# Modulation panels taken in pairs, and weight panels in a ring of five and six homes, in a decoder layer on eight cores

**Profile.** One profiled execution on the slowest core, in us unless ns is written; L12 is line 12 of the kernel. 1 busy time (PEld: TensorE's weight loads), 2 busy tenths in 40 slices (PEclk: granted clock), 3 DMA queues, 4 the chain that ended last, 5 costly groups with the idle time before them and its releaser, 6 DMA issues.

```text
span 1937.9 us, 30431 instructions; the slowest of 8 cores (1919.5 to 1937.9 us)
## 1 busy us (share of the span) xinstructions
PE 1850.9 (96%) x12428; PEld 1154.9 (60%) x12428; DVE 484.8 (25%) x1019; ACT 320.2 (17%) x579; POOL 128.1 (7%) x189
## 2 busy tenths in 40 slices
PE   3597999999999999899999999999999999999997
PEld 1354665566666666566666666666666666666664
DVE  0401631242111111245401102221012310110346
ACT  4333111411111111114510110000100001001121
POOL 0100011000000000100000000000000000000000
PEclk8798999999999999999999999999999999999998
DMA  9999673556666666984165664443342444434604
GB/s 246 156 149 164 121 131 70 98 118 116 114 119 116 110 109 110 173 218 77 31 123 101 107 108 88 74 79 66 66 74 52 83 79 76 74 66 75 123 1 185
DMA packets 54552, 205.66 MB, mean 106 GB/s; under 512 B 3664, under 2 KB 6224, under 8 KB 53904
## 3 DMA queue, kind: packets, MB, share of 16 engines
q0 software_dynamic: 45824, 174.07, 51.4%
q1 hardware_dynamic: 8160, 29.27, 4.4%
q10 hardware_dynamic: 432, 0.37, 0.1%
HBM read 367.92 MB, written 9.84 MB: 195 GB/s over the span
## 4 chain that ended last, share of the span: by engine, by line
PE 91%; DMA 7%; DVE 1%; issue 1%; ACT 0%; POOL 0%; DVEq 0%; SPq 0%; ACTq 0%; POOLq 0%
PE PS L297 83%; DMA ring<-w_ada 4%; PE PS L487 3%; PE PS L381 2%; DMA ring<-w_out 1%; PE PS L316 1%; DMA R<-xT 1%; DMA ring<-w_in 1%; PE PS L332 1%; DVE R L1344 0%; PE PS L559 0%; PE PS L360 0%; PE PS L503 0%; DVE SCR L1268 0%; POOL ring L1375 0%
## 5 line engine op out<-in xcount | busy, mean ns | idle before, releaser
L297 PE MATMUL PS<-R,ring 128*128 128x363 bf16 (+2 forms) x9664 | 1505.6, 318 | 0.8 <-ACT R L867 0.8
L297 PEld LDWEIGHTS PS<-R,ring 128*128 128x128 bf16 x9664 | 942.6, 98 | 547.3 <-issue 9.2
L1293 DVE TENSOR_TENSOR R<-PS,MISC 128x363 bf16<-128x363 f32 (+1 forms) x132 | 70.8, 536 | 572.7 <-PE PS L297 572.7
L880 ACT ACTIVATE MISC<-PS 128x363 f32<-128x363 f32 (+1 forms) x132 | 62.2, 473 | 662.5 <-PE PS L297 662.5
L1216 DVE TENSOR_TENSOR R<-PS,R 128x363 f32<-128x363 f32 (+1 forms) x96 | 51.3, 534 | 289.5 <-PE PS L297 288.9
L297 PE MATMUL PS<-R 128*128 128x363 bf16 (+1 forms) x768 | 121.2, 318 | 0.0
L1240 DVE SCALAR_TENSOR_TENSOR R<-PS,modT,R 128x363 f32<-128x363 f32 x128 | 76.3, 596 | 155.9 <-PE PS L297 148.0
L297 PEld LDWEIGHTS PS<-R 128*128 128x128 bf16 x768 | 75.1, 98 | 43.3
L822 ACT ACTIVATE R<-PS 128x363 f32<-128x363 f32 (+1 forms) x96 | 45.5, 474 | 307.8 <-PE PS L297 297.9
L1375 POOL DMA_DIRECT2D ring<-w_fi x44 | 31.4, 714 | 608.8 <-PE PS L297 482.0
L1375 POOL DMA_DIRECT2D ring<-w_ada x48 | 34.8, 724 | 527.9 <-PE PS L297 274.2
(11 more groups left out here) (139 smaller groups left out, 677.9 us busy)
## 6 DMA issues: line engine op xcount, KB each, us to landing
ring<-w_ada POOLq DMA_DIRECT2D x48, 1024.0 KB, 10.2
ring<-w_fi POOLq DMA_DIRECT2D x44, 1024.0 KB, 8.0
ring<-w_in POOLq DMA_DIRECT2D x33, 1024.0 KB, 10.0
R<-xT SPq DMA_DIRECT2D x4, 2180.0 KB, 22.7
R<-xT SPq DMA_DIRECT2D x8, 1088.0 KB, 44.0
ring<-w_pab POOLq DMA_DIRECT2D x16, 512.0 KB, 10.8
ring<-w_fo POOLq DMA_DIRECT2D x8, 1024.0 KB, 7.9
ring<-w_fm POOLq DMA_DIRECT2D x8, 768.0 KB, 7.6
```

What stands on the lines that cost most here:

```text
L297: ins = pe.matmul(PS[:, b, 0:n], lhsT=pan[:, k, i * 128:(i + 1) * 128], rhs=rhs[:, k, o0:o0 + n], start=k == 0, stop=k == nk - 1)
L880: act.activation(out=K.sg[:, j % 2, o0:o0 + n], in_=PS[:, K.bank_of[("gate", j, t)], 0:n], func=AF.Silu).then_inc(*K.evA.done(("gate", j, t)))
L1293: dve.tensor_tensor(out=K.actb[:, slot, o0:o0 + n], in0=PS[:, K.bank_of[("up", j, t)], 0:n], in1=K.sg[:, j % 2, o0:o0 + n], op=ALU.mult).t ...
```

**Starting point.**

- time, median of 3 runs: 1940.0 us (1937.74 to 1970.66)
- the profiled execution: 1939.41 us; span of the profile 1937.9 us (slowest core)
- spans of the eight cores: 1919.5 to 1937.9 us
- busy share PE / PEld / DVE / ACT / POOL: 96 / 60 / 25 / 17 / 7 %
- chain that ended last: PE 91 %, DMA 7 %, DVE 1 %, issue 1 %
- software DMA queue: 174.07 MB, 51.4 % of the 16 engines' span
- issue to landing, median: w_in (1024 KB) 10.0 us, w_ada (1024 KB) 10.2 us, w_out into the ring (1024 KB) 30.3 us

**Task.**

```python
mod = (silu(c) @ w_ada + b_ada).reshape(n, 6, 1, 2048)     # w_ada: 2048 x 12288
sh_m, sc_m, gt_m, sh_f, sc_f, gt_f = [mod[:, i] for i in range(6)]
h = rms(x, g_mix) * (1 + sc_m) + sh_m
b_gate, c_gate, hc, u, v, ga, gb = split(h @ w_in)         # 4 x 2048 prompt, 128 x 4 sample rows
ya = b_gate * conv3(c_gate * hc)
v = rms(gelu(v), g_v)
yb = gelu(u) * (causal(w_sg) mixes v within chunks of 128 + b_sg)
merged = sigmoid(ga) * (ya @ w_pa) + sigmoid(gb) * (yb @ w_pb)
x = x + gt_m * (merged @ w_out)
h2 = rms(x, g_ffn) * (1 + sc_f) + sh_f
gate, up = split(h2 @ w_ffn_in)                            # 2 x 5632
x = x + gt_f * ((silu(gate) * up) @ w_ffn_out)
y = rms(x, g_final)
```

**Modification.** The 32 later w_ada panels are taken as 16 pairs. A pair's row pass puts both panels into one PSUM bank, two groups of 32 partitions for each, and one column pass with a selection matrix of 34 columns serves both. The ticks stand at other panels (16 instead of 32, none in the last merge step). Panels still go through four homes up to the end of v. From the first u panel on the home that was used longest ago is taken: of five homes (the four and SCR), from the merge's third step on of six (MISC too), and from w_out on of the four again.

```diff
 def panel_list():
-            ticks[(what, i)] = list(range(ada[0], ada[0] + n))
+            ticks[(what, i)] = (ada[0], ada[0] + 1)
             panels.extend(("w_ada", p) for p in ticks[(what, i)])
-            ada[0] += n
+            ada[0] += 2
     for i in range(5, 12):
-        add("w_in", i, 1 if 6 <= i <= 10 else 0)
+        add("w_in", i, 1 if i in (6, 8, 10) else 0)
     for i in range(12, 16):
         add("w_in", i)
     for i in range(16, 20):
-        add("w_in", i, 1 if i > 16 else 0)
+        add("w_in", i, 1 if i in (17, 19) else 0)
     for pp in range(8):
-        add("w_in", 20 + 2 * pp, 1)
+        add("w_in", 20 + 2 * pp, 1 if pp < 7 else 0)
         add("w_pab", 2 * pp)
-        add("w_in", 21 + 2 * pp, 1)
+        add("w_in", 21 + 2 * pp)
         add("w_pab", 2 * pp + 1)
...
-            add("w_fi", j + 1, 1 if b == 0 else 0)
+            add("w_fi", j + 1, 1 if j in (2, 6, 10, 14) else 0)
...
-    slots += [i % NSLOT for i in range(len(panels) - early)]
+    to_v = panels.index(("w_in", 12)) - early
+    slots += [(i if i < to_v else i + 1) % NSLOT for i in range(panels.index(("w_in", 16)) - early)]
+
+    used = {n: max(i for i, slot in enumerate(slots) if slot == n) for n in range(NSLOT)}
+    for i in range(len(slots), len(panels)):
+        if panels[i] == ("w_in", 16):
+            used[SCR_SLOT] = -1
+        if panels[i] == ("w_in", 24):
+            used[MISC_SLOT] = -1
+        if panels[i] == ("w_out", 0):
+            del used[SCR_SLOT], used[MISC_SLOT]
+        n = min(used, key=lambda n: used[n])
+        used[n] = i
+        slots.append(n)

 # TensorE
+    def pair_rows(pair):
+        panels = [next_panel("w_ada", p) for p in pair]
+        for s, nm in reader6:
+            pe.wait_ge(*s.after(nm))
+        for q in range(8):
+            for g in range(4):
+                k = 2 * q + g % 2
+                ins = pe.matmul(PS[32 * g:32 * g + 32, 6, 0:256], lhsT=K.csilT[:, k, :], rhs=panels[g // 2][1][:, k, :], start=q == 0,
+                                stop=q == 7)
+        ins.then_inc(*K.full.done(("ada", pair)))
+        reader6[:] = [(K.modt, pair)]
+        for i, _ in panels:
+            K.panel_end[i] = ("ada", pair)
+
+    def pair_columns(pair):
+        pe.wait_ge(*K.modt.after(pair))
+        for s, nm in reader7:
+            pe.wait_ge(*s.after(nm))
+        for c in range(2):
+            ins = pe.matmul(PS[:, 7, 64 * c:64 * c + 2 * NR], lhsT=K.mt[:, ROWS.index(pair) % 2, 128 * c:128 * c + 128],
+                            rhs=K.cpa[:, SEL2:SEL2 + 2 * NR], start=True, stop=True)
+        ins.then_inc(*K.full.done(("mod", pair)))
+        reader7[:] = [(K.modv, pair)]
     def tick(what, i):
-        for p in K.ticks.get((what, i), ()):
+        pair = K.ticks.get((what, i))
+        if pair:
             flush()
-            ada_rows(p)
-            pend.append(lambda p=p: ada_columns(p))
+            pair_rows(pair)
+            pend.append(lambda: pair_columns(pair))

 # VectorE, for each pair
+        if 24 <= p < 40:
+            k = p - 24
+            dve.tensor_tensor(out=K.modT[:, 48 + k:50 + k, :], in0=cols[:, :, 0, :], in1=..., op=ALU.add)
+            for q in range(2):
+                ins = dve.tensor_scalar(out=K.modT[:, 64 + k + q, :], in0=cols[:, q, 1, :], ...)
...
 # GpSimd
             if before:
                 pool.wait_ge(*K.full.after(K.panel_end[before[-1]]))
+            elif K.slots[i] == SCR_SLOT:
+                pool.wait_ge(*K.full.after(("ada", BIAS[-1])))
+            elif K.slots[i] == MISC_SLOT:
+                pool.wait_ge(*K.dved.after(("yb", 7, 2)))
```

More of the change, by code:

```diff
@@ L27 @@
 NSLOT = 4
+SCR_SLOT, MISC_SLOT = 4, 5
 NBANK = 6
@@ L36 @@
 BIAS = [("bias", no) for no in range(4)]
-ROWS = list(range(16)) + BIAS + list(range(16, 48))
-G_MIX, G_FFN, G_FIN, B_ADA, W_CONV, HMASK, SEL, CPA = 0, 16, 32, 48, 144, 168, 169, 186
+ROWS = list(range(16)) + BIAS + [(p, p + 1) for p in range(16, 48, 2)]
+G_MIX, G_FFN, G_FIN, B_ADA, W_CONV, HMASK, SEL, SEL2, CPA = 0, 16, 32, 48, 144, 168, 169, 186, 220
 W_SG, W_4, CPW = 0, 1024, 1056
@@ L83 @@
     "xt0", "xt1", "xt2", "xt3", "xr0", "xr1", "xr2", "xr3", "xr4", "xr5", "xr6", "xr7", "o_cv", "o_sg", "o_y",
-    "ring0", "ring1", "ring2", "ring3", "first0", "first1", "first2", "wo4", "wo5", "wo6", "wo7", "fl4", "fl5", "fl6", "fl7",
+    "ring0", "ring1", "ring2", "ring3", "ring4", "ring5", "first0", "first1", "first2", "wo4", "wo5", "wo6", "wo7", "fl4", "fl5", "fl6", "fl7",
 ]
@@ L140, in __init__ @@
         self.first = [V(MISC, 0, BF16, [KC, 256]), V(SCR, 0, BF16, [KC, 256]), V(X, 0, BF16, [KC, 256])]
+        self.slot_home = [self.ring[:, n, :] for n in range(NSLOT)] + [V(SCR, 0, BF16, [4096]), V(MISC, 0, BF16, [4096])]
         self.shT = V(SCR, 8192, BF16, [KC, 32])
@@ L191, in __init__ @@
         self.xrs = [sigs["xr%d" % i] for i in range(8)]
-        self.rings = [sigs["ring%d" % i] for i in range(NSLOT)]
+        self.rings = [sigs["ring%d" % i] for i in range(NSLOT + 2)]
         self.firsts = [sigs["first0"], sigs["first1"], sigs["first2"]]
@@ L202, in panel_view @@
         n = 128 * 256 // 16 if self.panels[i][0] == "w_pab" else 3072 if self.panels[i][0] == "w_fm" else 4096
-        return self.ring[:, self.slots[i], 0:n].rearrange("p (k n) -> p k n", n=256)
+        return self.slot_home[self.slots[i]][:, 0:n].rearrange("p (k n) -> p k n", n=256)
     def samples(self, ap):
@@ L651, in tick @@
     def tick(what, i):
-        for p in K.ticks.get((what, i), ()):
-            rows(p)
+        pair = K.ticks.get((what, i))
+        if pair:
+            rows(pair)
     act.dma_start(out=K.cpb.rearrange("p k r -> p (k r)"), in_=K.I["cpb"][:, :]).then_inc(*K.p["p_b"].done("b", 16))
@@ L881, in silu @@
             *K.evA.done(("gate", j, t)))
-    act.wait_ge(*K.modv.after(39))
+    act.wait_ge(*K.modv.after((38, 39)))
     for m in range(KC):
@@ L949, in columns, with pair_columns @@
             dve.tensor_copy(out=K.shT[:, i:i + 2, 0:NR], in_=K.modT[:, i:i + 2, :]).then_inc(*K.dved.done(("sh", p - 8)))
[L950 to L955, removed]
+    def pair_columns(pair):
+        p = pair[0]
+        dve.wait_ge(*K.full.after(("mod", pair)))
+        cols = PS[:, 7, 0:128].rearrange("p (c r) -> p c r", r=64)[:, :, 0:2 * NR].rearrange("p c (q r) -> p q c r", r=NR)
+        if 24 <= p < 40:
+            k = p - 24
+            dve.tensor_tensor(out=K.modT[:, 48 + k:50 + k, :], in0=cols[:, :, 0, :],
+                              in1=K.cpa[:, B_ADA + 48 + k:B_ADA + 50 + k].unsqueeze(2).broadcast_to([128, 2, NR]), op=ALU.add)
+            for q in range(2):
+                ins = dve.tensor_scalar(out=K.modT[:, 64 + k + q, :], in0=cols[:, q, 1, :], scalar1=K.b1[:, 16 + k + q:17 + k + q],
+                                        scalar2=K.cpa[:, G_FFN + k + q:G_FFN + k + q + 1], op0=ALU.add, op1=ALU.mult)
+            ins.then_inc(*K.modv.done(pair))
@@ L956, in columns @@
         else:
             i = 32 + 2 * (p - 16) if p < 24 else 80 + 2 * (p - 40)
-            dve.tensor_tensor(out=K.modT[:, i:i + 2, :], in0=PS[:, 7, 0:64].rearrange("p (c r) -> p c r", r=32)[:, :, 0:NR],
-                              in1=K.cpa[:, B_ADA + i:B_ADA + i + 2].unsqueeze(2).broadcast_to([128, 2, NR]),
-                              op=ALU.add).then_inc(*K.modv.done(p))
+            dve.tensor_tensor(out=K.modT[:, i:i + 4, :].rearrange("p (q c) r -> p q c r", c=2), in0=cols,
+                              in1=K.cpa[:, B_ADA + i:B_ADA + i + 4].rearrange("p (q c) -> p q c", c=2).unsqueeze(3).broadcast_to(
+                                  [128, 2, 2, NR]), op=ALU.add).then_inc(*K.modv.done(pair))
@@ L962, in tick @@
     def tick(what, i):
-        for p in K.ticks.get((what, i), ()):
-            pend.append(p)
+        pair = K.ticks.get((what, i))
+        if pair:
+            pend.append(pair)
     pend = []
     def flush():
-        for p in pend:
-            columns(p)
+        for pair in pend:
+            pair_columns(pair)
         del pend[:]
@@ L1294, in up @@
                           op=ALU.mult).then_inc(*K.evD.done(("up", j, t)))
-    dve.wait_ge(*K.modv.after(39))
+    dve.wait_ge(*K.modv.after((38, 39)))
     for m in range(KC):
@@ L1373, in load @@
                 pool.wait_ge(*K.full.after(K.panel_end[before[-1]]))
+            elif K.slots[i] == SCR_SLOT:
+                pool.wait_ge(*K.full.after(("ada", BIAS[-1])))
+            elif K.slots[i] == MISC_SLOT:
+                pool.wait_ge(*K.dved.after(("yb", 7, 2)))
             w = I[what][no]
-            pool.dma_start(out=K.ring[:, K.slots[i], 0:w.ap[1][1]], in_=w, max_dma_last_dim=MAXD).then_inc(*K.rings[K.slots[i]].done(i, 16))
+            pool.dma_start(out=K.slot_home[K.slots[i]][:, 0:w.ap[1][1]], in_=w, max_dma_last_dim=MAXD).then_inc(*K.rings[K.slots[i]].done(i, 16))
     def load_first(no):
@@ L1518 @@
     sel = np.zeros((128, NR), np.float32)
+    sel2 = np.zeros((128, 2 * NR), np.float32)
     for g in range(4):
```

(3 more changed lines are left out.)

**Effect.** New time over old: 0.9923, so faster.

| | before | after |
|---|---|---|
| time, median of 5 runs each | 1940.0 us | 1925.4 us |
| ratio after / before | | 0.9923 (0.9904 to 0.9942) |
| span of the profile, slowest core | 1937.9 us | 1924.4 us |
| spans of the eight cores | 1919.5 to 1937.9 us | 1913.5 to 1924.4 us |
| start of v, eight cores | 292.2 to 304.5 us | 294.3 to 304.2 us |

The ratio is worth 14.9 us (11 to 19). The row on the stretch from v to the end says more than the medians. The cores reach v spread over 12 us before and 10 us after, at 298.8 us on average in both; the spread is there already at about 190 us.

The account below looks back on a forecast made before the run. The prediction took TensorE as the bound and summed 5.3 + 1.6 + 5.4 + 1.4 = 13.7 us saved, less 0.7 us at the start of v. Likeliest 1927 us, between 1918 and 1935; within 2% 0.95.

Parts of the forecast that it names:

- the slowed matmuls behind it: Start of w_out: the 32 matmuls after the wait take some 4.95 us instead of 6.38, another 1.4 us saved.
- The passes: Modulation ticks, panels taken in pairs: 5.3 us from column passes and 1.6 us from row-pass change-overs, 6.9 us saved.
- 16 column passes: Modulation ticks: 16 column passes fall away with pairs, counted at 0.33 us each, 5.3 us saved.
- shared change-overs: Row passes: at most 0.2 us a pair is change-over now paid once; half taken, 1.6 us saved.
- The wait at w_out: Before the first w_out panel: TensorE's wait of 5.4 us goes, since six homes let the load out some 20 us sooner.
- the late home: First w_out load: issued only at 784.55 because its home held a last-merge-step panel, landing 27.8 us later; 5.4 us wait.
- the six homes: Ring ahead of w_out: its first two panels take homes read one merge step earlier, some 20 us sooner; 5.4 us wait goes.
- the way to the other side: Convolution and v: pairs sharing four homes make panels late, 25 us more and 14 back, 1951 us; no separate chance given.
- the loss at v: Start of v: its two panels wait for the convolution's last pair, with about 15 us to land; 0.7 us taken off.

**Why the time fell, and where the prediction was right and wrong.**

**The main cause.** The kernel became 14.9 us faster by the ratio (1940.0 to 1925.4 us, ratio 0.9923), through two things of similar size. Eight to nine microseconds are modulation passes: 16 pairs for 32 single panels. From v to the end, where 13 of the 16 pairs stand, the four cores without a wait gained 7.6 us. Six to seven are a wait of TensorE in front of w_out, and the slowed matmuls behind it, on the four cores that reach v later than the others: these gained 14.2 us over the same stretch. The wait came from a w_out panel that was issued late and behind a burst of 3.5 MB. The kernel after has neither the late issue (the panel now goes out 40 us ahead of its use) nor the burst (the last merge step has no modulation panel at which the loads stand). Either half of the change ends that wait. With the new ring alone and single passes no core waited for the panel, and the kernel took 1933.0 us (ratio 0.9970). With the pairs alone, in four homes, no core waited for it either, but new waits in the merge took the gain (1939.0 us). The step from the ring alone to the whole change, 9 us by the ratios, is the pairs.

**The passes: right in kind, too small in size.** The prediction counted 5.3 us for 16 column passes and 1.6 us for shared change-overs, 6.9 us. The chain on core 0 gives the whole of it. One half of a merge step in the kernel before, with its one tick (463.86 to 487.08, 23.22 us):

```profile
463.86 0.55 PE PS L316 x16
464.41 3.81 PE PS L297 x24
468.22 0.35 PE PS L332 x4
468.57 18.51 PE PS L297 x120
487.08 0.55 PE PS L316 x16
```

and a whole step in the kernel after, with its one pair (586.39 to 632.25, 45.86 us):

```profile
586.39 0.99 PE PS L360 x32
587.38 3.81 PE PS L312 x24
591.18 0.36 PE PS L373 x4
591.55 40.70 PE PS L312 x264
632.25 0.99 PE PS L360 x32
```

Two halves are 46.44 us, so a pair saves 0.58 us, 9.2 us for 16. Of the 0.58, 0.34 is the column pass (2 x 0.35 less 0.36) and 0.11 the row pass (2 x 0.55 less 0.99), both near what was predicted. The rest, 0.13 us, the prediction did not count: the main stream itself is shorter where it is cut less often (2 x 22.32 us for 288 matmuls against 44.51). The 9.2 us carry the merge's saving over to all 16 pairs; the first feed-forward block gives the same 0.58 us (two repeats of 30.62 us against one of 60.66), and the 7.6 us measured from v on hold 13 of the 16. The Trainium skill, "TensorEngine Tiling (Array Packing)", section Key Properties, has it that a change of tiling mode drains TensorE. The 0.99 us for 32 row matmuls against 2 x 0.55 agrees with a cost per change, but no run here takes it apart.

**The wait at w_out: right in size, half right in its reason.** The prediction priced the wait at 5.4 us and the slowed matmuls behind it at 1.4, and on core 4 both went, 6.8 us. The slowed matmuls are TensorE's clock: in the 3 us after the wait the granted clock was 0.54 of full speed, near the lower of its two levels, 1.2 of 2.4 GHz, and 1.00 in the next stretch; without the wait it stayed at 1.00. What does not hold is the reason, as the prediction gave it: that the load was issued late "because its home held a panel of the last merge step", and that its 27.8 us were simply what it takes. With the pairs, but w_out's panels issued as late as in the kernel before, the first one landed in 8.2 to 8.4 us and no core waited for it; with the two w_out loads ahead of it late as well, 11.8 to 14.8 us, no wait, 1923.8 us. In the kernel before the same load, issued 1 us sooner before its use (22.5 us against 21.5), took 20.4 to 28.4 us. The difference is what was put into the queue just ahead of it: a modulation panel and a w_pab panel, 1.5 MB, which GpSimd issued only when the modulation panel's home came free, with two w_out panels held up behind them. With those 1.5 MB put back, as loads that nothing uses, the landing went to 22.5 to 31.2 us, seven cores waited 3.3 to 9.8 us, and the ratio rose from 0.9919 to 0.9974, some 11 us. So the late home alone does not make the wait; a late issue and a full queue together do. That the earlier homes would have ended it with the queue as full as before is likely, since 40 us cover even a landing of 31.2, but no run had that. The late home counts for the panels behind the first: with the loads late five cores waited 0.7 to 2.7 us for those.

**Swapping alone does not help.** In the kernel before, with the first w_out panel issued ahead of the two others, that panel came in time (10.2 to 11.6 us) and the second came 3.1 to 5.6 us late; 1937.8 us, ratio 0.9989. The second runs beside the loads of the residual x, which SyncE starts there with or without the swap, and now also close behind the two others (2 MB, 14 us ahead of it and not 22). The Trainium skill, "DMA: Bandwidth & Descriptors", section Issuing engines are not separate DMA queues, has it that transfers of all engines run on the same 16 DMA engines and interleave. The trace agrees, with 20.6 to 23.1 us for that panel, where a panel of the same size with nothing ahead of it took 8.2 to 8.4.

**What the six homes are for.** The prediction gave them the wait at w_out. With pairs in four homes there was no wait at w_out, but the kernel took 1939.0 us, no faster than before (ratio 1.0003): in the merge the second gate panel of a step could go out only when the first had been read and took 8 to 11 us (core 4), and TensorE waited up to 11.1 us in all on a core for gate panels, with some 1.7 us of slowed matmuls behind such a wait to add. This is the way to the other side that the prediction named, late panels because pairs share few homes, and it put it into the convolution stage and v. There four homes were kept, and it cost little: 2.2 us at v on one core, 0 to 0.5 on the others, for which the prediction had taken off 0.7 us.

**The sum.** For the slowest core the prediction had 13.0 us: 6.9 + 6.8 - 0.7. Measured by terms it is 9.2 + 6.8 - 2.2 = 13.8; the spans of the slowest cores differ by 13.5 us, the medians by 14.6. The passes were put 2.3 us too small and the loss at v 1.5 us too small, and the two cancelled in part; that the total came so close is to that extent luck.

**What stays open.** In the kernel before, the load took 20.4 to 22.4 us on the cores that had reached v by 297.3 us, and 26.7 to 28.4 on those that reached it after 300; only the latter waited for it. In the 14.8 us behind its issue core 4, behind, moved 159 GB/s and core 0, ahead, 187, both with the DMA engines' share at 1.03 or more. That a core that is behind runs its loads beside another core's is likely, and was not tried. The Trainium skill, "HBM Reference", section Specifications (TRN2), says that two cores share a domain's bandwidth. No run here shows that this is the reason.

**What to carry to other kernels.**

Before giving a late load an earlier home, look at what is put into the queue just ahead of it, and at where the issuing engine stands: one load that waits for its home holds up all loads behind it whose homes are free, and releases them in a burst. When an inserted pass is priced by its own rows, compare a whole repeat of the loop with and without it too; the stream around it pays as well. A change that takes two homes at a time needs the ring to grow with it, and the stage to look at is the one with the shortest panels.

**What the runs showed of the hardware that was not expected.**

The landing of one 1 MB load ranged from 8.2 to 31.2 us with what had been issued ahead of it: 8.2 to 8.4 us with nothing in the 18 us ahead, 10.2 to 11.6 with 1.5 MB within 8.4 us, 11.8 to 14.8 with 2 MB within 7.5 us, 20.4 to 31.2 with 3.5 MB within 8.4 us; under the same 3.5 MB the cores of one kernel still differed by 8 to 9 us. The cores start v 7.5 to 15 us apart in every profiled run, and a wait that only the late ones have sets the time of the kernel.
